# Decoder layer on eight cores: VectorE sums the samples' products for keys, values and six B chunks, and key groups share rounds

### What does this kernel compute?

```python
xn = rms_norm(hp, norm_pre_mix)                      # D_MODEL = 2048
q, k, v, gb, gc, hc = split_proj(xn @ w_in)          # 1024, 256, 256, 1024, 1024, 1024
a = swa_prompt(q, k, v, sinks, bias_band, mask_band) # window 128, 16 heads, 4 kv heads of 64
u = gc * hc
c = gb * causal_conv(u_ext, conv_w)                  # three taps
mix = concatenate([a, c]) @ w_out
hp = hp + rms_norm(mix, norm_post_mix)
hp = hp + rms_norm(swiglu(rms_norm(hp, norm_pre_ffn), w_gate, w_up, w_down), norm_post_ffn)   # D_FF = 5632
# the sample tokens hs go through the same layer, with swa_sample on cache_k, cache_v
# returned: y_prompt, y_sample, the last keys, values and conv inputs of both
```

### Which lines change?

For keys and values, the products of the two sample tokens (group C) go to VectorE for all four chunks; groups A and B of two neighbouring tiles then share one round of four column groups, so that two tiles take three rounds (four before). The even and odd tiles' sums stand in different partitions; ScalarE copies them to SBUF, and TensorE adds them through the identity matrix, and folds VectorE's sums, after chunk 12. In the B set, VectorE sums the samples' products for six of the eight chunks, into the part of `xt` that the earlier tokens had used, and they are folded in after chunk 36. VectorE's sums for the output projection move later among its other work. At the end the fold of the down projection moves two chunks ahead, the last chunk is worked group by group, and each group's norm and output steps follow it on their own PSUM bank.

```diff
--- before.py
+++ after.py
@@ -77,10 +77,12 @@
 WIDE = [c for c in range(CHUNKS) if c not in NARROW]
 LEADS = [c for c in range(CHUNKS) if c % 2 == 0 or c < SINGLE_FIRST or c >= CHUNKS - SINGLE_LAST]
 SUMMED_K = {S_OUT: range(1, 12, 2), S_DOWN: range(1, 40, 2)}
+SUMMED_K[S_KV] = range(DEPTH[S_KV] // PER[S_KV])
+SUMMED_K[S_B] = range(6)
 for s in range(S_FF, S_DOWN):
     SUMMED_K[s] = range(1, 14, 2)
 SUMMED_K[S_FF] = range(SKEW, 15, 2)
-SUMMED = [FIRST[s] + k for s in range(S_OUT, SETS) for k in SUMMED_K[s]]
+SUMMED = [FIRST[s] + k for s in sorted(SUMMED_K) for k in SUMMED_K[s]]
 H_TILE = [sum(FF_WIDTHS[:i]) * QUADS // P for i in range(len(FF_WIDTHS) + 1)]
 
 V_PRE_MIX, V_CONV = 0, KT
@@ -124,6 +126,9 @@
         x_q, e = place("x_q", [P, len(OWNS), ROW], e)
         x_p, e = place("x_p", [P, KT, PREV], e)
         part_a0, _ = place("part_a0", [P, SLOT], over_prevs)
+        part_k0, over = place("part_k0", [P, 2 * KV], over_prevs)
+        part_k1, over = place("part_k1", [P, 2 * KV], over)
+        assert over <= e
         mix, e = place("mix", [P, KT, 3 * GN], e)
 
         xp_sum, e = place("xp_sum", [P, PREV], e)
@@ -186,7 +191,8 @@
         hp, late = place("hp", [P, 3, ROW], late)
         h_op, late = place("h_op", [P, FT, 3 * GN], late)
         part_b0, late = place("part_b0", [P, SLOT], late)
-        part = ((part_a0, part_a1), (part_b0, part_b1))
+        part = {s: ((part_a0, part_a1), (part_b0, part_b1))[(s - S_OUT) % 2] for s in range(S_OUT, SETS)}
+        part[S_KV] = part_k0, part_k1
 
         ps = ctx.enter_context(nc.psum_tensor("ps", [P, 8, 512], F32))
         vec = const[:, K_VEC:K_VEC + NVEC]
@@ -194,7 +200,7 @@
 
         landed = [sem(f"landed{i}") for i in range(RING)]
         chunk_used, early_done = sem("chunk_used"), sem("early_done")
-        summed, folded = sem("summed"), sem("folded")
+        summed, folded, b_folded = sem("summed"), sem("folded"), sem("b_folded")
 
         x_in_own, x_in_prev, const_in, gain_in = sem("x_in_own"), sem("x_in_prev"), sem("const_in"), sem("gain_in")
         table_in, kcache_in, vcache_in, state_in = sem("table_in"), sem("kcache_in"), sem("vcache_in"), sem("state_in")
@@ -203,6 +209,7 @@
 
         squared, sums_done, root_ready, rstd_ready = sem("squared"), sem("sums_done"), sem("root_ready"), sem("rstd_ready")
         x_t, x_ready, xp_summed, xp_ready = sem("x_t"), sem("x_ready"), sem("xp_summed"), sem("xp_ready")
+        kv_raw, kv_folded = sem("kv_raw"), sem("kv_folded")
         kv_scale_ready, v_new_in = sem("kv_scale_ready"), sem("v_new_in")
         zq_ready, zkv_ready, zc_ready, zu_ready, zb_ready = (sem("zq_ready"), sem("zkv_ready"), sem("zc_ready"),
                                                              sem("zu_ready"), sem("zb_ready"))
@@ -264,14 +271,14 @@
                 return BANKS[s][g], 0
             pair = 2 * (s % 2)
             if s == S_KV:
-                return pair + (g in PREVS), 0
+                return pair + 1, 0
             return (pair, g * n) if g < C else (pair + 1, 0)
 
         def acc(s, g):
 
             bank, at = region(s, g)
             if s == S_KV:
-                i = PREVS.index(g) if g in PREVS else g
+                i = PREVS.index(g)
                 return ps[GN * i:GN * i + GN, bank, 0:2 * KV]
             return ps[:, bank, at:at + WIDTH[s]]
 
@@ -279,6 +286,8 @@
 
             if g == C and S_FF <= s < S_DOWN:
                 engine.wait_ge(folded, s - S_OUT + 1)
+            elif g == C and s == S_B:
+                engine.wait_ge(b_folded, 1)
             elif g == C or s == S_KV:
                 engine.wait_ge(chunk_used, FIRST[s + 1])
             else:
@@ -292,6 +301,12 @@
 
             return 16 * sum(1 for i in LEADS if i <= c and i % RING == lead_of(c) % RING)
 
+        def part_of(s, t, at, n):
+
+            if s == S_B:
+                return xt[:, KT // NS * t + at // PREV:KT // NS * t + (at + n) // PREV, len(OWNS) * GN:]
+            return part[s][t][:, at:at + n]
+
         def slot_of(c):
 
             at = lead_of(c) % RING * SLOT + (c - lead_of(c)) * QUADS * PER[SET_OF[c]] * WIDTH[SET_OF[c]]
@@ -299,7 +314,7 @@
 
         def summed_by(c):
 
-            return NS * sum(1 for i in SUMMED if i <= c)
+            return NS * sum(PER[SET_OF[i]] for i in SUMMED if i <= c)
 
         def working(engine):
 
@@ -310,11 +325,13 @@
         PP_BANK, PO_BANK, PV_BANK, PD_BANK, PDO_BANK, PVD_BANK = 4, 6, 4, 6, 7, 6
         X_BANK = (4, 5, 6)
         HP_BANK, H_BANK = (7, 1, 2), (0, 7, 0)
-        X_SUM, MIX_SUM, HP_SUM, Y_SUM = 3, 6, 0, 7
+        X_SUM, MIX_SUM, HP_SUM, Y_SUM = 3, 6, 0, (7, 0, 1)
 
         ASK_PREV, ASK_KC = 5, 2
         E_PREV, E_REL = 6, 7
+        E_KVF = 12
         E_QT, E_KVT, E_S, E_SD, E_P, E_PV, E_PD, E_PVD, E_UT, E_BT = 9, 13, 15, 18, 21, 25, 27, 29, 31, 37
+        E_BF = 36
         E_HP, LAG = FIRST[S_FF] + SKEW, 2
 
         N_OWN, N_PREV, N_MIX, N_HP, N_Y = range(5)
@@ -399,7 +416,7 @@
                 pool.dma_start(k_cache, cache_k).then_inc(stored, 16)
                 pool.wait_ge(vcache_in, 16)
                 pool.dma_start(v_cache, vc[:]).then_inc(stored, 16)
-                pool.wait_ge(zkv_ready, 1)
+                pool.wait_ge(zkv_ready, 2)
                 pool.dma_start(v_new[:], zkv[OWN:W, 0, KV:2 * KV]).then_inc(v_new_in, 16)
                 pool.dma_start(kv_rows, zkv[0:W, 0]).then_inc(stored, 16)
                 pool.wait_ge(u_ready, 4)
@@ -467,9 +484,11 @@
                 nc.scalar.activation(by_tile(q_dec[:], 2), by_quad(ps[:, 5, 0:2 * P], 2)[:, :, :, 0:NS], ACT.Copy,
                                      scale=HEAD ** -0.5).then_inc(q_out, 1)
                 done(act, S_KV)
+                nc.scalar.activation(zkv[:, 0], ps[:, 2], ACT.Copy).then_inc(kv_raw, 1)
                 act.wait_ge(kv_scale_ready, len(OWNS))
+                nc.scalar.activation(zkv[:, 1], ps[:, 3], ACT.Identity, scale=scale_of(N_PREV, 0)).then_inc(zkv_ready, 1)
+                act.wait_ge(kv_folded, 1)
                 nc.scalar.activation(zkv[0:3 * GN, 0], ps[0:3 * GN, 2], ACT.Identity, scale=kv_scale[0:3 * GN, 0:1]).then_inc(zkv_ready, 1)
-                nc.scalar.activation(zkv[:, 1], ps[:, 3], ACT.Identity, scale=scale_of(N_PREV, 0)).then_inc(zkv_ready, 1)
                 act.wait_ge(kv_tr, 1)
                 nc.scalar.activation(kv_sb[:, :, PREV:T], ps[:, 6, 0:KVT * P].rearrange("p (j t) -> p j t", j=KVT)[:, :, 0:W],
                                      ACT.Copy).then_inc(kv_out, 1)
@@ -535,9 +554,12 @@
                         nc.scalar.activation(by_tile(h_op[:, H_TILE[i]:H_TILE[i + 1], GN * g:GN * g + GN], n // P),
                                              by_quad(ps[:, H_BANK[g], 0:n], n // P), ACT.Copy).then_inc(h_ready, 1)
                 load_table(ACT.Sqrt)
-                for g in OWNS:
-                    square_of_sums(S_DOWN, N_Y, g)
-                    root_of(N_Y, Y_SUM, g)
+                square_of_sums(S_DOWN, N_Y, A)
+                square_of_sums(S_DOWN, N_Y, B)
+                root_of(N_Y, Y_SUM[A], A)
+                square_of_sums(S_DOWN, N_Y, C)
+                root_of(N_Y, Y_SUM[B], B)
+                root_of(N_Y, Y_SUM[C], C)
 
         @block.tensor
         def _(pe):
@@ -549,11 +571,6 @@
 
                 if s == S_Q:
                     pe.wait_ge(x_ready, g + 1)
-                elif s == S_KV:
-                    if g == A:
-                        pe.wait_ge(root_ready, ROOTS[N_PREV])
-                    if g in PREVS:
-                        pe.wait_ge(xp_ready, 1)
                 elif s == S_C:
                     pe.wait_ge(zq_ready, 3)
                 elif s == S_H:
@@ -566,7 +583,7 @@
                     if g == C:
                         pe.wait_ge(pvd_out, 1)
                         pe.wait_ge(filled, 3)
-                        pe.wait_ge(zb_ready, 3)
+                        pe.wait_ge(zb_ready, 2)
                 elif s == S_FF:
                     pe.wait_ge(xf_ready, g + 1)
                 elif s == S_FF + 1:
@@ -586,13 +603,13 @@
 
                 n = WIDTH[s]
                 pe.wait_ge(filled, 5)
-                pe.wait_ge(summed, summed_by(FIRST[s + 1]))
+                pe.wait_ge(summed, summed_by(FIRST[s + 1] - 1))
                 for t in range(NS):
                     for j in range(QUADS):
                         mm = nc.tensor.matmul(acc(s, C)[GN * j:GN * j + GN], fold[:, GN * t:GN * t + GN],
-                                              part[(s - S_OUT) % 2][t][:, j * n:j * n + n],
-                                              start=False, stop=closes and t == NS - 1)
-                mm.then_inc(folded, 1)
+                                              part_of(s, t, j * n, n),
+                                              start=False, stop=closes and t == NS - 1, skip_group_check=s == S_B)
+                mm.then_inc(b_folded if s == S_B else folded, 1)
 
             def sum_squares(norm, bank, g=None):
 
@@ -619,23 +636,50 @@
```

(111 more changed lines are left out.)

### What does the profiler show before the change?

How to read it: one execution, slowest core, us unless ns; L and a number is a source line. 1 busy time by engine, 2 the same in 40 slices (tenths; PEclk the granted TensorE clock), 3 DMA queues, 4 the chain that set the end, 5 groups by cost and what they waited for, 6 DMA issues and landing times.

```text
span 506.4 us, 11438 instructions; the slowest of 8 cores (446.5 to 506.4 us)
## 1 busy us (share of the span) xinstructions
PE 484.9 (96%) x5331; PEld 185.2 (37%) x5331; DVE 326.1 (64%) x227; ACT 48.8 (10%) x122; POOL 15.4 (3%) x29
## 2 busy tenths in 40 slices
PE   4969999999999999999999999999999999999995
PEld 3533346665643333323233232334444323222221
DVE  1040003511589047939969949969779799999943
ACT  3012012400020023010001010001000010000002
POOL 3000121000100000000000000000000000000000
PEclk9989999999999999999999999999999999999998
DMA  7999999999999997999999999999999999999951
GB/s 278 413 431 428 343 353 428 426 400 349 340 368 408 427 383 294 428 430 427 425 426 428 427 428 425 421 425 424 426 422 430 427 428 427 426 424 430 428 241 64
DMA packets 16319, 199.48 MB, mean 394 GB/s; under 512 B 2043, under 2 KB 2253, under 8 KB 3328
## 3 DMA queue, kind: packets, MB, share of 16 engines
q1 hardware_dynamic: 15120, 195.57, 93.5%
q0 software_dynamic: 1008, 2.96, 1.6%
q10 hardware_dynamic: 144, 0.22, 0.1%
HBM read 197.50 MB, written 1.50 MB: 393 GB/s over the span
## 4 chain that ended last, share of the span: by engine, by line
PE 75%; DMA 11%; DVE 8%; issue 6%; SPq 1%; ACT 0%
PE ps L632 62%; DMA ring<-in_weights 11%; DVE part_b L878 7%; PE ps L627 5%; PE ps L592 3%; PE ps L546 2%; SPq L352 1%; PE ps L772 0%; PE ps L756 0%; PE ps L761 0%; PE ps L734 0%; PE ps L603 0%; DVE y_sb L1015 0%; DVE zg L863 0%; DVE part_b L875 0%
## 5 line engine op out<-in xcount | busy, mean ns | idle before, releaser
L632 PE MATMUL ps<-ring,xf 128*32 128x512 f32 (+1 forms) x1976 | 197.3, 557 | 0.0
L632 PEld LDWEIGHTS ps<-ring,xf 128*32 128x32 f32 x1976 | 63.4, 110 | 127.4 <-issue 127.4
L632 PE MATMUL ps<-ring,h_op 128*32 128x512 f32 x896 | 98.8, 593 | 3.2 <-DMA ring<-in_weights 3.2
L632 PE MATMUL ps<-ring,xt 128*32 128x256 f32 x1536 | 88.9, 388 | 5.0 <-DMA ring<-in_weights 4.9
L878 DVE SCALAR_TENSOR_TENSOR part_b<-ring,h_op,part_b 128x2048 f32<-128x2048 f32 x38 | 86.2, 2347 | 0.0
L878 DVE SCALAR_TENSOR_TENSOR part_a<-ring,xf,part_a 128x2048 f32<-128x2048 f32 (+1 forms) x36 | 75.3, 2170 | 0.0
L878 DVE SCALAR_TENSOR_TENSOR part_b<-ring,xf,part_b 128x2048 f32<-128x2048 f32 (+1 forms) x34 | 70.9, 2161 | 0.0
L632 PEld LDWEIGHTS ps<-ring,xt 128*32 128x32 f32 x1536 | 49.6, 112 | 40.7 <-DMA ring<-in_weights 6.4
L632 PEld LDWEIGHTS ps<-ring,h_op 128*32 128x32 f32 x896 | 27.9, 110 | 71.6 <-issue 60.1
L632 PE MATMUL ps<-ring,mix 128*32 128x512 f32 x336 | 37.0, 593 | 0.0
L627 PE MATMUL ps<-ring,xt 128*32 128x512 f32 x224 | 27.9, 595 | 0.0
(11 more groups left out here) (143 smaller groups left out, 178.4 us busy)
## 6 DMA issues: line engine op xcount, KB each, us to landing
ring<-in_weights SPq DMA_DIRECT2D x76, 2048.0 KB, 15.8
ring<-in_narrow SPq DMA_DIRECT2D x16, 1536.0 KB, 12.1
ring<-in_weights SPq DMA_DIRECT2D x8, 1024.0 KB, 15.7
x_p<-in_x_prev SPq DMA_DIRECT2D x1, 1024.0 KB, 19.5
x_q<-in_x_in SPq DMA_DIRECT2D x1, 768.0 KB, 5.0
bias<-bias_rows POOLq DMA_DIRECT2D x2, 384.0 KB, 12.5
gain<-in_gains POOLq DMA_DIRECT2D x1, 768.0 KB, 21.5
out_y_q<-y_sb SPq DMA_DIRECT2D x3, 256.0 KB, 2.0
```

What stands on the lines that cost most here:

```text
L632: mm = nc.tensor.matmul(acc(s_, g)[GN * j:GN * j + GN], operand(s_, g, k), slot_of(c)[:, at:at + n], start=opens, stop=k == last and not ( ...
```

### How long did it take before?

| | |
|---|---|
| time, median of 3 runs | 508.19 us (507.92 to 508.78) |
| profiled execution: its time | 508.19 us |
| profiled execution: span of the slowest core (core 5) | 506.4 us |
| spans of the other three working cores | 504.7 to 504.9 us |
| granted TensorE clock, working cores | 0.992 to 0.994 |
| TensorE matmul busy | 484.9 us (96%) |
| VectorE busy | 326.1 us (64%) |
| ScalarE, GpSimd busy | 48.8 us (10%), 15.4 us (3%) |
| DMA | 199.48 MB, mean 394 GB/s |
| chain that ended last | PE 75%, DMA 11%, DVE 8%, issue 6% |

### What was predicted before the run?

TensorE was taken to set the time, with DMA the second limit. From 508.2 us, less 9.8 net on TensorE, less 2 at the end, plus 0.7 of waiting, came 497.1; it named 497.3 us, range 494.5 to 502.0.

### Faster or slower?

Run time went down by 1.5%.

The changed kernel took 500.71 us (500.27 to 500.92, 4 runs) against 508.41 us (507.92 to 508.78) before: ratio 0.9848, 95% interval 0.9832 to 0.9864, 7.7 us or 1.5% faster. The forecast was 497.3 us, 10.9 us or 2.1% less than 508.2; the time lies in its range, and 3.2 of the forecast microseconds did not come.

What follows compares the result with a forecast made beforehand.

Steps and rivals of the forecast that it cites:

- Three rounds for four in keys and values, 6.9 us: Key/value stage: three rounds for two tiles remove a quarter of about 27.5 us of TensorE time, 6.9 us.
- The key/value fold, 1.5 us, and 0.7 of waiting for VectorE: After keys/values: four passes at about 0.4 us or more, near 1.5 us; TensorE waits 0.7 us for VectorE's sums.
- Six B chunks without the samples, 5.3 us, less 0.9 for the fold: B stage: six chunks drop 16 TensorE records each, saving 5.3 us; 16 fold records add 0.9 us.
- VectorE just keeps up: VectorE's new sums, 23 and 30 us: key/value ones end around 65 us, B ones finish just in time for TensorE's copies.
- Group by group saves 2 us at the end: Kernel's end: working the last chunk group by group, not VectorE serving three groups in turn, saves about 2 us.
- TensorE stays the limit to the end; the weights land some microseconds earlier: Whole kernel: earlier release lets DMA recover some idle, landing moves forward some microseconds, and TensorE remains the limit.
- some 7 us behind the last product: Kernel's end: some 7 us pass after the last product, in which VectorE serves three groups in turn.
- The landing at 487.10 us: End of the kernel before: the last weight chunk was said to land just before 487.10 us.
- the 9.65 us behind it for backlog: End of the kernel before: 9.65 us of TensorE backlog was said to stand behind the last chunk's landing.
- The feared case: VectorE's copies held behind sums awaiting chunks; TensorE stalls three or four times for 3 to 4 us; 510 us; slower 0.05.

### Why the time fell by 7.7 us and not by 11

The main cause of the gain: TensorE has 7.2 us less to do in the key/value and B stages, ahead of the last standstill of the weight DMA near 190 us, and it reaches the end: the last pair of weight chunks landed 7.1 us earlier. With the B set put back alone the kernel took 504.86 us, 4.2 more than the changed kernel's 500.71; with keys and values put back alone single cores took 2.9 us more; with the old end put back the stretch from the last pair of chunks to the last output step took 0.5 us more. 4.2, 2.9 and 0.5 make 7.6.

Point by point, as the forecast had it.

- **Three rounds for four in keys and values, 6.9 us.** Right: the rounds took 20.9 us for 27.6, 6.7 less.
- **The key/value fold, 1.5 us, and 0.7 of waiting for VectorE.** This step failed. The fold cost 3.8 us and waited for nothing (VectorE's last sum ended 3 us ahead of it). Its matmuls are 64 and 32 columns wide in turn, and none ran beside another: eight records took 3.8 us in all. With the 64 columns split into two pieces of 32, twelve records cost 1.6 us. The Trainium skill, "TensorEngine Tiling (Array Packing)", section "Key Properties", says that changing the tiling mode, and not just the tile, drains TensorE. Taking the two widths as two modes, neighbours of different width can't overlap by that rule, and the 3.8 us for 1.6 agree. The forecast had counted passes as if they overlapped like those of the rounds. 1.6 us of the missing gain lie here.
- **Six B chunks without the samples, 5.3 us, less 0.9 for the fold.** Right: 5.2 and 0.9.
- **VectorE just keeps up.** Right for the time: no wait of TensorE for VectorE in the changed kernel's trace. But the margin was thin. With the fold 2.2 us cheaper, three of four cores waited 1.2 to 2.2 us for the samples' probabilities, because VectorE stood before its first B sum for 5.4 to 6.3 us, until that chunk landed. On the one with 2.2 us the granted clock then fell to 0.71 for a stretch, which took another 1.7 us, and this core ended last. The next limit is thus the weights' arrival near 99 us, through VectorE's program order. That is what the profiled execution shows; the median of that kernel, 499.86 us where 498.9 was expected, is off by less than its uncertainty.
- **Group by group saves 2 us at the end.** This step failed: it is 0.5 us (16.7 us from the last pair's start to the last output step before, 16.2 after). The forecast overlooked that the old order already had the last chunk's groups one after another, with a fold of 1.72 us between B and C, in which ScalarE and VectorE could work on A and B. Moving the fold ahead shortened A's and B's lead on C from 3.4 and 2.6 us to 2.1 and 1.3, so most of the gain is a trade. It also counted some 7 us behind the last product as time of VectorE's steps; these took 4.5 us, and the rest was the last output's store. With the fold put back between B and C, the stretch was 15.7 us: 1 us better behind the last product, half of it lost ahead of it, where a second norm matmul stood. Here lie another 1.5 us of the missing gain.
- **TensorE stays the limit to the end; the weights land some microseconds earlier.** The first half is wrong, though the sum did not suffer. The landing at 487.10 us was taken for the last chunk's, and the 9.65 us behind it for backlog; it is the last pair's, and they are the records of that pair and of the two single chunks behind it. In the last 35 to 50 us TensorE waits for each pair (4.89 us apart, 4.50 of work), before and after. The gain arrives by another way: the weight DMA stands still near 190 us, because the ring is full, for some 3 us before and after; its restart hangs on TensorE, which was there 7.4 us earlier (data moved again at 189 us instead of 196), and from there it runs at 426 GB/s until the last pair, which landed 7.1 us earlier. With 4.7 us of folds left out behind that point the kernel took 500.63 us, unchanged; TensorE's waits merely began at 415 instead of 446 us.

Missing in all: 1.6 for the fold, 1.5 for the tail, 0.3 in the sizes of rounds and products, 3.4 us. The forecast's sum gave 497.1 us, a gain of 11.1, and the measured gain is 7.7, which is 3.4 less; the time named, 497.3, lay 0.2 above the sum. The feared case, several stalls of TensorE behind VectorE's copies and 510 us, did not come. What stays open is how far the kernel would go with the cheap fold if VectorE's first B sum did not stand ahead of the copies; that order was not tried.

### What carries over to other kernels?

Look for the last stretch in which the weight DMA stands still: work saved ahead of it counts in full, as long as the standstill lasts, and work saved behind it, where the DMA runs without a gap, counts for nothing until the last landing that TensorE waits for (4.7 us saved gave 0 here); behind that landing it counts again. Before matmuls are priced as running side by side, see that they all have the same width: here four that alternated between 64 and 32 columns cost like serial ones, 3.8 us for 1.6. And a block of work that looks like delay at the end may be what hides the other engines' steps: ask what runs beside it before it is moved.

### What did the runs show of the hardware?

Matmuls on 32 columns run four at a time, two records each: eight records took 0.86 us. Where widths 64 and 32 alternated, two records took 0.98 to 1.00 us in the first three matmuls, and none overlapped.

Which core is the slowest is often settled at the start, by when its clock falls. Every 48 records of that stage took 2.80 us at a granted clock of 1.00, and 4.1 to 4.5 us where the clock had fallen, so part of them at the lower of its two levels, 1.2 GHz instead of 2.4. On core 1 after the change, TensorE had waited 3.2 us for a chunk; the clock was 0.57 from 28 to 32 us, but the loss vanished in the wait for the next chunk, of which 0.26 us was left, and the clock was back at 1.00. On core 3 the clock was 1.00 there; it waited 2.7 and then 1.95 us for the two chunks, and the clock was 0.67 from 32 to 36 us, where no wait was left to hide it. Core 3 from 32 us, then core 1 from 28 us, after:

```profile
32.00:36.00 4.00, 3.78 (x48) 1.96 (x48) 1.04 (x1) 0.00 (x0) 0.00 (x0) 0.67 1.01 430
```

```profile
28.00:32.00 4.00, 4.00 (x48) 2.00 (x40) 2.71 (x1) 1.25 (x1) 0.00 (x0) 0.57 1.03 438
```

It is so in all eight profiled executions: of their 32 working cores, the 12 with a granted clock of 0.59 to 0.72 from 32 to 36 us began keys and values at 41.0 to 41.5 us, and the other 20, at 0.93 to 1.00, at 39.3 to 39.8 us. The later start passes to the end like any other time ahead of the standstill (498.8 us for 497.1), and since the slowest core is the metric, differences of under 2 us between kernels are better read core for core, between cores with the same start.
